# A gated-MLP mixing stage: the bias of two PSUM banks written by ScalarE, and the row normalisation split between VectorE and GpSimd

**Trace summary.** The page is one execution under the profiler, slowest core; times in us unless marked ns, Lnnn a source line. Parts: engine busy times, 40 slices in busy tenths (PEclk is TensorE's granted clock), DMA queues, the critical chain, the costliest instruction groups (busy, mean ns, idle before and its releaser), DMA issues.

```text
span 1236.0 us, 25041 instructions; the slowest of 8 cores (1226.5 to 1236.0 us)
## 1 busy us (share of the span) xinstructions
PE 1197.2 (97%) x8880; PEld 656.7 (53%) x8880; DVE 844.0 (68%) x1474; ACT 733.7 (59%) x1404; POOL 636.5 (51%) x757
## 2 busy tenths in 40 slices
PE   5999999999898999999999999999999999999997
PEld 2666666566343445444466666566644444554443
DVE  4588887777594278636577777877769515875487
ACT  3788888788323367531368888888842435763300
POOL 5377667567412555662036667657650254567500
PEclk9999999999998999999999999999999999999999
DMA  8486678877848930499347777798675694008512
GB/s 213 83 161 134 144 162 173 155 137 162 187 129 103 163 67 2 71 148 185 108 112 153 135 163 127 154 182 181 152 164 143 116 162 76 1 1 135 105 68 77
DMA packets 103783, 157.38 MB, mean 127 GB/s; under 512 B 66544, under 2 KB 68592, under 8 KB 103664
## 3 DMA queue, kind: packets, MB, share of 16 engines
q0 software_dynamic: 22896, 78.80, 40.1%
q1 hardware_dynamic: 80768, 76.98, 23.5%
HBM read 192.73 MB, written 27.00 MB: 178 GB/s over the span
## 4 chain that ended last, share of the span: by engine, by line
PE 85%; DMA 5%; DVE 4%; ACT 2%; issue 2%; POOL 2%; SPq 0%; POOLq 0%; DVEq 0%; ACTq 0%
PE PS L305 85%; DMA ARENA<-ARENA 1%; DMA XT<-ARENA 1%; DMA ARENA<-xp 1%; DMA WBIG<-woa 1%; POOL ARENA L1473 1%; DVE ARENA L1147 1%; DVE ARENA L1157 1%; DVE ARENA L1144 1%; ACT L685 1%; ACT ARENA L761 0%; DVE ARENA L1032 0%; POOL ARENA L1414 0%; DVE ARENA L1160 0%; DVE ARENA L1115 0%
## 5 line engine op out<-in xcount | busy, mean ns | idle before, releaser
L305 PE MATMUL PS<-XT,WH 128*128 128x512 bf16 x2560 | 590.4, 381 | 6.1 <-ACT ARENA L815 3.4
L305 PEld LDWEIGHTS PS<-XT,WH 128*128 128x128 bf16 x2560 | 243.4, 98 | 277.0 <-issue 13.9
L305 PE MATMUL PS<-WBIG,OT 128*128 128x512 bf16 x1024 | 228.3, 381 | 4.9 <-DMA WBIG<-woa 2.7
L305 PEld LDWEIGHTS PS<-WBIG,OT 128*128 128x128 bf16 x1024 | 99.1, 98 | 123.7 <-issue 9.3
L685 ACT ACT_TABLE_LOAD x108 | 138.6, 1283 | 3.0 <-PEq L141 1.1
L1167 DVE SCALAR_TENSOR_TENSOR ARENA<-ARENA,PS 128x512 f32<-128x512 f32 (+1 forms) x80 | 46.6, 591 | 136.0 <-ACT ARENA L816 136.0
L305 PE MATMUL PS<-WH,XT 128*128 128x128 bf16 x2048 | 129.5, 219 | 0.0
L1429 POOL TENSOR_TENSOR ARENA<-ARENA 128x4 f32<-128x4 f32 x64 | 43.3, 676 | 154.3 <-DVE ARENA L1032 154.3
L305 PEld LDWEIGHTS PS<-WH,XT 128*128 128x128 bf16 x2048 | 119.6, 98 | 4.1
L1473 POOL TENSOR_TENSOR ARENA<-ARENA,GB 128x512 bf16<-128x512 f32 (+1 forms) x68 | 86.7, 1302 | 65.9 <-DVE ARENA L1194 65.9
L305 PE MATMUL PS<-WBIG,XT 128*128 128x512 bf16 x512 | 112.8, 379 | 0.0
(11 more groups left out here) (162 smaller groups left out, 1879.5 us busy)
## 6 DMA issues: line engine op xcount, KB each, us to landing
WH<-wia POOLq DMA_DIRECT2D x64, 512.0 KB, 8.7
ARENA<-s SPq DMA_DIRECT2D x32, 512.0 KB, 5.3
sso<-ARENA SPq DMA_DIRECT2D x32, 512.0 KB, 7.6
WH<-wuz POOLq DMA_DIRECT2D x32, 512.0 KB, 9.0
ARENA<-xp SPq DMA_DIRECT2D x24, 512.0 KB, 6.2
WBIG<-woa POOLq DMA_DIRECT2D x32, 256.0 KB, 5.6
WBIG<-wv POOLq DMA_DIRECT2D x16, 512.0 KB, 11.6
WBIG<-wob POOLq DMA_DIRECT2D x16, 512.0 KB, 8.0
```

The source lines that it names most:

```text
L305: return pe.matmul(out, lhsT=lhsT, rhs=rhs, start=start, stop=stop, skip_group_check=True)
```

**Old kernel.**

- median of 3 runs (us): 1241.32 (1239.72 to 1242.11)
- profiled execution: its own time (us): 1237.02
- profiled execution: span of the slowest core (us): 1236.0
- spans of the 8 cores (us): 1226.5 to 1236.0
- TensorE busy (us): 1197.2 (97%)
- VectorE busy (us): 844.0 (68%)
- ScalarE busy (us): 733.7 (59%)
- GpSimd busy (us): 636.5 (51%)
- TensorE's share of the chain that ended last: 85%
- mixing stage of the first pass, 440 to 514 us: busy TensorE / VectorE / ScalarE / GpSimd (us): 73.43 / 60.79 / 52.35 / 44.90
- mixing stage of the second pass, 1032 to 1115 us: the same (us): 82.46 / 68.76 / 58.63 / 49.07

**Reference program.**

```python
def chunk_gmlp_branch(x, w_in, lnv_g, lnv_b, w_s, b_s, w_out):
    proj = x @ w_in                                           # (B, L, 3*E_B)
    u, v = jnp.split(jax.nn.gelu(proj[..., :2 * E_B]), 2, axis=-1)
    z = proj[..., 2 * E_B:]
    v = layer_norm(v, lnv_g, lnv_b)
    ...
    mixed = jnp.einsum('gts,bnsgc->bntgc', w_causal, vc) + b_s.T[None, None, :, :, None]
    mixed = mixed.reshape(bsz, n_chunks * CHUNK_B, E_B)[:, :seq_len]
    out = u * mixed * jax.nn.silu(z)
    return out @ w_out, v
```

**Modification.** Ahead of the mixing stage of a pass TensorE makes the bias of banks 6 and 7 alone (`bias_tiles`), and VectorE copies it to SBUF, into the room of `LNB`. Tile 0 of the pass is mixed on top of what lies in the banks. For tiles 1 to 7 ScalarE copies the bias from SBUF into banks 6 and 7 (`bias_again`) after it has read them for the tile before, and the mixing matmuls add to it, with no bias matmul of their own. Banks 4 and 5 and the decode tile keep theirs. Of the normalisation of the full tiles, VectorE now does `(v - mean) * gain` with one scalar_tensor_tensor, without waiting for the row scale, and GpSimd multiplies by the row scale with a tensor_scalar. The load of `LNB` for the second normalisation waits for the last `bias_again`.

```diff
+            def bias_tiles(p):
+                for j in (2, 3):
+                    take(4 + j, "vrr", 5 + 2 * p + j)
+                    mm(bank(4 + j), LL[:, j * 128:(j + 1) * 128], RR[:, (j % 2) * 512:(j % 2 + 1) * 512], True, True).then_inc(S["prr"], 1)
...
 # mix(p, n), TensorE
-                    take(4 + j, *(("vmo", VMO[tt, j]) if (tt, j) in VMO else ("amix", AMO[tt, j])))
+                    done = ("vmo", VMO[tt, j]) if (tt, j) in VMO else ("amix", AMO[tt, j])
+                    there = ti < 8 and j >= 2
+                    if there and n:
+                        pe.wait_ge(S["apb"], 14 * p + 2 * n + j - 3)
+                        owner[4 + j] = done
+                    else:
+                        take(4 + j, *done)
...
-                        mm(bank(4 + j, tw, 128, (g % gpb) * tw), ng[g // 4][0:tw, (g % 4) * 128:(g % 4 + 1) * 128], wt, g % gpb == 0, False)
-                    if ti < 8:
+                        ins = mm(bank(4 + j, tw, 128, (g % gpb) * tw), ng[g // 4][0:tw, (g % 4) * 128:(g % 4 + 1) * 128], wt,
+                                 not there and g % gpb == 0, there)
+                    if ti < 8 and not there:
                         ins = mm(bank(4 + j), LL[:, j * 128:(j + 1) * 128], RR[:, (j % 2) * 512:(j % 2 + 1) * 512], False, True)
-                    else:
+                    elif ti == 8:
...
 # ScalarE, called after mix_out(p, n - 1) for n = 1 to 7
+            def bias_again(p, n):
+                if n == 1:
+                    a.wait_ge(S["vrr"], 8 + 2 * p)
+                for j in (2, 3):
+                    a.activation(out=bank(4 + j), in_=BIAS[j - 2], func=AF.Copy)._wait_ge(S["amix"], AMO[TB[p] + n - 1, j]).then_inc(S["apb"], 1)
...
 # v_norm(p, n), VectorE
-                v.wait_ge(S["ars"], x + 1)
+                if VTILES[p][n] == 8:
+                    v.wait_ge(S["ars"], x + 1)
...
-                    v.tensor_scalar(out=vg, in0=vg, scalar1=st[0:rows, 24:25], scalar2=st[0:rows, 26:27], op0=ALU.subtract,
-                                    op1=ALU.mult)._wait_ge(S["vag"], x + 1).then_inc(S["vnorm"], 1)
...
+                        v.scalar_tensor_tensor(out=vg, in0=vg, scalar=st[0:rows, 24:25], in1=GB[0:rows, nb * 512:(nb + 1) * 512],
+                                               op0=ALU.subtract, op1=ALU.mult)._wait_ge(S["vag"], x + 1).then_inc(S["vnorm"], 1)
...
 # VectorE, ahead of the mixing stage
+                for j in (2, 3):
+                    v.tensor_copy(out=BIAS[j - 2], in_=bank(4 + j))._wait_ge(S["prr"], 5 + 2 * p + j).then_inc(S["vrr"], 1)
...
 # scaled(p, n), GpSimd
+                if ti < 8:
+                    g.wait_ge(S["ars"], ln_index(p, "v", n) + 1)
                 for nb in range(4):
-                    g.tensor_tensor(out=NG[n % 2][nb][0:rows, :], in0=VG[n % 2][nb][0:rows, :], in1=GB[0:rows, nb * 512:(nb + 1) * 512],
-                                    op=ALU.mult)._wait_ge(S["vnorm"], 4 * tt + nb + 1).then_inc(S["gng"], 1)
+                    if ti < 8:
+                        g.tensor_scalar(out=NG[n % 2][nb], in0=VG[n % 2][nb], scalar1=STT[ln_index(p, "v", n) % 4][:, 26:27], scalar2=None,
+                                        op0=ALU.mult)._wait_ge(S["vnorm"], 4 * tt + nb + 1).then_inc(S["gng"], 1)
...
 # SyncE
                 load_gain(1)
+                s.wait_ge(S["apb"], 14 * (p + 1))
                 load_bias(1)
```

More of the change, by code:

```diff
@@ L131 @@
     "ac0 ac1 axh atz atq atg asq alf ae2 ae1 aG arln arex asts aske assq aslf asG ase2 ase1 asrln asrex "
-    "aln ars axb agu ath agv amix "
+    "aln ars axb agu ath agv amix apb "
     "vc vc1 vxh aV vscan vB vA vmask vst vbg vsV vsscan vsA vsmask vsbg vVM vX vrr  vvs "
@@ L217, in build_nc @@
         epsc = lbc[:, 80:81]
+        BIAS = [LNB[:, 0:512], LNB[:, 512:1024]]
         halfU, halfS = LNB[:, 0:128], LNB[0:64, 128:192]
@@ L649, in program_pe @@
                     pe.wait_ge(S["d_ll"], 96)
+                bias_tiles(p)
                 for n in range(NT[p]):
@@ L966, in program_act @@
                         mix_out(p, n - 1)
+                    if 1 <= n < 8:
+                        bias_again(p, n)
                 order = uz_order(p, 1)
@@ L1190, in v_norm @@
                 st = STT[x % 4]
-                v.wait_ge(S["ars"], x + 1)
+                if VTILES[p][n] == 8:
+                    v.wait_ge(S["ars"], x + 1)
                 for nb in range(4):
                     vg = VG[n % 2][nb][0:rows, :]
-                    v.tensor_scalar(out=vg, in0=vg, scalar1=st[0:rows, 24:25], scalar2=st[0:rows, 26:27], op0=ALU.subtract,
-                                    op1=ALU.mult)._wait_ge(S["vag"], x + 1).then_inc(S["vnorm"], 1)
+                    if VTILES[p][n] == 8:
+                        v.tensor_scalar(out=vg, in0=vg, scalar1=st[0:rows, 24:25], scalar2=st[0:rows, 26:27], op0=ALU.subtract,
+                                        op1=ALU.mult)._wait_ge(S["vag"], x + 1).then_inc(S["vnorm"], 1)
+                    else:
+                        v.scalar_tensor_tensor(out=vg, in0=vg, scalar=st[0:rows, 24:25], in1=GB[0:rows, nb * 512:(nb + 1) * 512],
+                                               op0=ALU.subtract, op1=ALU.mult)._wait_ge(S["vag"], x + 1).then_inc(S["vnorm"], 1)
             def mix_out(p, n):
@@ L1345, in program_dve @@
                 v.wait_ge(S["guz"], UZN[p, 0, "end"])
+                if p == 0:
+                    v.wait_ge(S["d_gb"], 16)
+                v.wait_ge(S["vn2"], res_index(p, "a", NT[p]))
+                for j in (2, 3):
+                    v.tensor_copy(out=BIAS[j - 2], in_=bank(4 + j))._wait_ge(S["prr"], 5 + 2 * p + j).then_inc(S["vrr"], 1)
                 for n in range(NT[p]):
@@ L1471, in scaled @@
                     g.wait_ge(S["pmix"], MIX[tt - 2, 3])
+                if ti < 8:
+                    g.wait_ge(S["ars"], ln_index(p, "v", n) + 1)
                 for nb in range(4):
-                    g.tensor_tensor(out=NG[n % 2][nb][0:rows, :], in0=VG[n % 2][nb][0:rows, :], in1=GB[0:rows, nb * 512:(nb + 1) * 512],
-                                    op=ALU.mult)._wait_ge(S["vnorm"], 4 * tt + nb + 1).then_inc(S["gng"], 1)
+                    if ti < 8:
+                        g.tensor_scalar(out=NG[n % 2][nb], in0=VG[n % 2][nb], scalar1=STT[ln_index(p, "v", n) % 4][:, 26:27], scalar2=None,
+                                        op0=ALU.mult)._wait_ge(S["vnorm"], 4 * tt + nb + 1).then_inc(S["gng"], 1)
+                    else:
+                        g.tensor_tensor(out=NG[n % 2][nb][0:rows, :], in0=VG[n % 2][nb][0:rows, :], in1=GB[0:rows, nb * 512:(nb + 1) * 512],
+                                        op=ALU.mult)._wait_ge(S["vnorm"], 4 * tt + nb + 1).then_inc(S["gng"], 1)
             def cache_rows(nb):
@@ L1665, in program_pool @@
                             load_big(wv, 7)
-                if p == 0:
-                    g.wait_ge(S["d_gb"], 16)
                 for n in range(NT[p]):
```

**Forecast.** TensorE was taken to pace the mixing stage. 14 tiles at 0.1 to 0.2 us over before, 0.4 us a pass ahead and 0.6 us at each first tile were given as +1 to +4 us: 1243.8 us, range 1234 to 1251 us.

**After the run.** Run time went up by 0.53%.

The changed kernel takes 1247.05 us (median of 8 runs, 1243.41 to 1249.79); the kernel before, in 8 runs, has a median of 1240.03 us. The ratio is 1.0053 with a 95% interval of 1.0037 to 1.0069: slower by 6.6 us, 4.6 to 8.6 us.

What follows compares the result with a forecast made beforehand.

Steps and rivals of the forecast that it cites:

- What the removed matmuls are worth: TensorE, mixing stage: 28 of 64 bias matmuls leave it at 0.22 us each, 6.1 us.
- ScalarE's copies are free: ScalarE, mixing stage: 28 bias copies of about 0.6 us fit between its mixing copies and the next Gelu.
- VectorE gains nothing by not waiting for the row scale: VectorE's normalisation: its preceding multiply ends after the row scale is there, so nothing starts earlier.
- GpSimd's new multiply: GpSimd's normalisation: tensor-scalar at 3 ns a column, 1.7 us at 512, 6.8 to 7.0 us for four.
- a possible extra, to end at 1250 us: Normalisation: if VectorE's two-input form slows GpSimd in addition, the kernel ends at 1250 us; no chance of its own.
- the matmuls ahead: TensorE ahead of the mixing stages: 4 separate bias matmuls, costing 0.4 us a pass.
- the forecast of +1 to +4 us: Whole kernel: predicted change in time from the slower tiles, the matmuls ahead and each first tile.
- How the lateness turns into time: Last mixing quarter: wanted at 9.2 us, ready about 10.4 us after projections; half stays, period about 8.8 us, not 8.24.
- The first tile of a pass: Mixing stage, first tile of each pass: some 0.6 us more.
- The other side: GpSimd's tensor-scalar at or under 1.4 us: no TensorE waits, 1235.5 us; chance of faster by over 0.2%: 0.36.

**Why the prediction was right, and where it missed.**

**The main cause.** The change is slower because GpSimd's four multiplies of a tile became longer, 7.2 us instead of 5.1 us, and end after TensorE is ready to mix the last quarter. With the old normalisation put back and the bias part kept, the kernel took 1227.17 us beside 1238.07 us for before; with the new normalisation alone it took 1245.77 us beside the same. GpSimd's tensor_scalar is the larger part: with the bias part in place it lengthens the first stage by 4.3 us by itself, VectorE's two-input form by 1.2 us, and both together by 6.7 us. The tile period was 8.66 us before, 9.09 us after, 8.23 us with the bias part alone and 9.20 us with the normalisation alone.

**What the removed matmuls are worth.** The prediction said that TensorE paces the stage, that 28 matmuls of 0.22 us leave it, 32 in the tiles less 4 ahead of the stages, and that this 6.1 us would come out if nothing else stood in the way. With the bias part alone the traces show 6.2 us less in the stages and behind them and 0.9 us more ahead of them, 5.3 us; timed it was 6.7 to 12.5 us. The step was right. Of the missing 0.8 us, half is a wait for VectorE behind the last tile of the first pass, half a longer wait for GpSimd at the first tiles.

**ScalarE's copies are free.** Right: 28 copies of 606 ns, and no compute engine waited for one in either trace; only the queue that issues the next load of `LNB` did, as the change has it. The kernel with all of them and the old normalisation is the fastest of all that ran.

**VectorE gains nothing by not waiting for the row scale.** Right but for the first tile of a pass: in the others its instructions start when the multiply with the mixed banks is over, 1.54 us after the projections of the next tile begin, and 1.55 us after them with the old form. At the first tile nothing stands ahead of them, and they start 6.84 us after the first Gelu instead of 7.77 us; GpSimd's multiplies, which wait for the row scale there, start 0.6 us earlier and still end 1.4 us later.

**GpSimd's new multiply.** The prediction read two small tensor-scalar instructions of the preparation, 0.36 us at 64 columns and 0.55 us at 128, and took their slope to 512 columns: 1.7 us each, 6.8 to 7.0 us for four. Measured were 7.2 us, so the sum was nearly right, but made of other parts: with no VectorE normalisation beside it one takes 1.55 us, less than the estimate, and the first of each four, which runs beside VectorE, takes up to 2.58 us. The extrapolated instructions had no VectorE instruction beside them; the second part is an effect between the two engines that was named in the prediction as a possible extra, to end at 1250 us, and not put into the sum. It is what the sum lacked: with VectorE's old form beside GpSimd's new one the stages and the end show 1.4 + 1.3 - 0.5 us and the matmuls ahead 0.9 us, 3.1 us over before, inside the forecast of +1 to +4 us; VectorE's new form adds 2.4 and 2.5 us to the two stages.

**How the lateness turns into time.** Said was that the four end 10.4 us after the projections of their tile, that half of the lateness stays, and that the period is 8.8 us. The way was right, down to the wait at the last quarter; the waits come at every second tile. The term that was mis-sized is the end of the chain: 10.9 us after the mixing matmuls begin, as the first multiply starts 0.23 us later than before and not 0.1 us, and the four take 7.2 us. With 6.9 us from a mixing's end to the next mixing's start, the period is half of 10.92 + 0.36 + 6.9, 9.09 us; the 0.36 us, from the last multiply's end to the end of the mixing, are one wait and four matmuls. Against 8.66 us these are 0.43 us a tile where 0.1 to 0.2 us were forecast. The first tile of a pass cost 1.2 us, forecast were 0.6 us; the matmuls ahead cost 0.43 us a pass, as forecast.

**The sum.** The prediction's own terms, 14 tiles at 0.1 to 0.2 us, 0.4 us a pass ahead and 0.6 us at each first tile, add up to 3.4 to 4.8 us, not to the +1 to +4 us that it wrote. The traces show 8.0 us and the timed runs 4.6 to 8.6 us, both above the forecast of +1 to +4 us. That the predicted time of 1243.8 us lies only 3 us under the measured 1247.05 us is in part luck: it started from 1241.32 us, the median of before in three runs, where eight runs give 1240.03 us.

**The other side.** The case for 1235.5 us asked for a tensor-scalar of 1.4 us or less. At its shortest it is 1.55 us; the fall from there to the waits is short: with the old VectorE form beside it, four took 6.57 us, and the first stretch was already 1.4 us longer than before (76.4 against 75.0), in spite of the matmuls that are gone.

**What to carry to other kernels.**

An engine that is 51% busy can still set the pace: ask how much slack the chain has from its start to the moment at which the pacing engine wants its end, here, with the bias part alone, its 5.1 us of multiplies a tile ended 0.5 us before TensorE took up its last two quarters. Taking work off the pacing engine eats that slack too, so a change that does both this and a lengthening of the chain should be tried in two halves; here one half was worth 0.8% and the other took all of it back and more. Two engines that read SBUF side by side are costed as a pair, by rows in which they overlap.

**What the runs showed of the hardware.**

- GpSimd's tensor_scalar of 128x512 (f32 to bf16, multiplied by a value per partition) takes 1.55 us with no VectorE normalisation beside it, and its tensor_tensor of the same size 1.15 us at the shortest and 1.30 us in the mean. The form with one tensor input is the slower. The Trainium skill, page "GPSIMD Engine Reference", section "4.1 Engine selection", has it that GpSimd's one-input operations run roughly at line rate and two-input ones about twice as slow as VectorE's. The trace does not agree on the first: VectorE's tensor_scalar of the same 512 columns took 0.53 us at the shortest, a third of GpSimd's.
- VectorE and GpSimd slow each other. VectorE's four scalar_tensor_tensor with both tensors in SBUF took 4.54 us beside GpSimd's tensor_tensor and 3.09 us beside its tensor_scalar, 0.74 us each at the shortest; its four tensor_scalar took 3.59 and 2.71 us, 0.53 us each at the shortest (four times 0.53 us would be 2.1 us). GpSimd's four lost 0.6 to 0.7 us to VectorE's two-input form. The Trainium skill, page "SBUF — State Buffer", section "Who interferes with whom", states that a VectorE instruction with two SBUF inputs contends with a GpSimd instruction that reads SBUF; the runs agree.
- To write the bias of a bank of 128x512 from SBUF into PSUM takes ScalarE 0.61 us, where the bias matmul takes TensorE 0.22 us. On the engine with room the longer instruction cost nothing.
